# Second feed-forward product as 2x2 block products, its steps interleaved with the first product's

## The edit

The second product is cut into 2x2 blocks too: a pair of neighbouring blocks of `G`, the two column halves, and 256 output rows, with 7 multiplications. Its eleven pairs are taken in three chunks of 4, 4 and 3 pairs, and each chunk with four groups of 256 rows gives 12 steps a layer, which are put in between the 22 steps of the first product (`STEP`); all 34 go through the same machinery of sums, copies and low parts. A step of the second product multiplies by the norm factor (chunks 0 and 1) and adds to `XT`. The operands B11, T1, B21, B22, T4, T3, T2 of each pair are made from the gate's PSUM set by ScalarE and VectorE (`g_...`), and the set is free when they are done (`pg_free`). For the first 16 row blocks the norm factor is left off one of the two factors, and ScalarE copies that one out of PSUM where VectorE multiplied. The diff, cut to its core (loads, ring addresses, the start of the next stage and the removed plain product are left out):

```diff
+STEP = (ups(0, 9) + [x for m in range(4) for x in downs(0, m) + ups(9 + m, 10 + m)] + ups(13, 17)
+        + [x for m in range(3) for x in downs(1, m) + ups(17 + m, 18 + m)] + ups(20, 22) + downs(1, 3) + downs(2, 0, 1, 2, 3))
+NST = len(STEP)
+CHUNK = [(0, 4), (4, 4), (8, 3)]
+AT_STEP = {x: n for n, x in enumerate(STEP)}
+PHASES = [("in0", 10, 20), ("out0", 4, 8), ("up0", 0, 2 * NST),
...
-LATE = KF - 4
 PE_SEQ = [(0, "A11"), (0, "S1"), (0, "S2"), (0, "A12"), (0, "S3")]
-for _p in range(1, KF):
+for _p in range(1, NST):
     PE_SEQ += [(_p, "A11"), (_p - 1, "A22"), (_p - 1, "S4")] + [(_p, _o) for _o in ("S1", "S2", "A12", "S3")]
-PE_SEQ += [(KF - 1, "A22"), (KF - 1, "S4")]
+PE_SEQ += [(NST - 1, "A22"), (NST - 1, "S4")]
 HI_SEQ = [(0, _o) for _o in ("A11", "S1", "S3", "S2", "A12")]
 LO_SEQ = list(HI_SEQ)
-for _p in range(KF):
+for _p in range(NST):
...
+        _q += [(_p + 1, "A11")] * (_p + 1 < NST) + [(_p, "S4")]
+        _q += [(_p + 1, "A12"), (_p + 1, "S1")] * (_p + 1 < NST)
...
+        G_PLACE = {"B11": 0, "T1": 1, "B21": 2, "B22": 3, "T4": 4, "T3": 5, "T2": 6}
+        LAST_PAIR = {0: (FB, FBR, 8), 7: (FB, FBR, 10), 2: (FB, FBR, 0), 9: (FB, FBR, 2), 4: (FB, FBR, 4),
+                     6: (BL, BLR, 3), 11: (BL, BLR, 0), 12: (BL, BLR, 1), 13: (BL, BLR, 2),
+                     1: (FB, FBR, 9), 3: (FB, FBR, 1), 5: (FB, FBR, 5), 8: (FB, FBR, 11), 10: (FB, FBR, 3)}
+
+        def g_block(j, i, count=1, raw=False):
+
+            if j < 10:
+                return (GPR if raw else GP)[:, j % 6, i:i + count, :]
+            high, plain_view, at_block = LAST_PAIR[i]
+            x = plain_view if raw else high
+            if len(x.shape) == 4:
+                return x[:, at_block // 4, at_block % 4:at_block % 4 + count, :]
+            return x[:, at_block:at_block + count, :]
+
+        def one_block(j, i, raw=False):
+
+            return g_block(j, i, 1, raw).rearrange("p a c -> p (a c)")
+
+        def g_part(j, name, n):
+
+            return one_block(j, G_PLACE[name] + 7 * n)
...
+            def product(p, op, qs=None):
+                par, other, nq = (U0[name] + p) % 2, OTHER[op], blocks(p)
+                what = STEP[p]
                 bank = M[:, 2, 0:HALF] if op in ("S2", "S3", "A22") else PG[:, par, int(op in ("S1", "S4")), 0:HALF]
                 wh, wl = home(WH, l, op), home(WL, l, op)
-                for q in qs:
+                for q in range(nq) if qs is None else qs:
                     if p == 0:
                         pe.wait_ge(b_ok.sem, 16 * l + 4 * q + {"B11": 1, "T1": 2, "B21": 3, "B22": 3}.get(other, 4))
+                    if what[0] == "down":
+                        j = CHUNK[what[1]][0] + q
+                        if what[2] == 0:
+                            pe.wait_ge(gp_ok.sem, 2 * KF * l + 4 * j + NO_OF_PAIR[other])
                     for n, w in ((0, wh), (1, wh), (0, wl)):
-                        mm = pe.matmul(bank, w[:, q * P:(q + 1) * P], x_part(other, n, q),
+                        x = x_part(other, n, q) if what[0] == "up" else g_part(j, other, n)
+                        mm = pe.matmul(bank, w[:, q * P:(q + 1) * P], x,
                                        start=op in ("A11", "S1", "S2") and q == 0 and n == 0 and w is wh,
-                                       stop=op in ("A12", "A22", "S4") and q == 3 and w is wl,
+                                       stop=op in ("A12", "A22", "S4") and q == nq - 1 and w is wl,
                                        skip_group_check=True)
-                if q == 3:
+                if q == nq - 1:
                     (tile_done if op in ("A12", "S4") else u_prod).on(mm)
...
-                    elif p - 2 < LATE:
-                        pe.wait_ge(g_ready.sem, G0[f"down{l}"] + p - 1)
                     else:
-                        pe.wait_ge(t_gate.sem, KF * l + p - 1)
+                        pe.wait_ge(pg_free.sem, NST * l + p - 1)
                 if op == "S2" and p:
-                    pe.wait_ge(tile_out.sem, U0[name] + 2 * p + 1)
+                    pe.wait_ge(m_free.sem, NST * l + p)
...
+        def scaled_late(p):
+
+            return p < 2 * CHUNK[2][0]
...
+            def lower_rows(p):
+
+                what, Y, rows = STEP[p], turn(p)[1], M[:, 2:4, 0:HALF]
                 wait_product(dve, l, p, "A22")
+                if what[0] == "up":
+                    tile_out.n += 1
+                    u_add.n += 1
+                    dve.tensor_tensor(Y, Y, X1[:, :], ALU.add).then_inc(u_add.sem, 1)
+                    if p == 0:
+                        rstd(1)
+                    dve.wait_ge(u_add.sem, u_add.now)
+                    if scaled_late(what[1]):
+                        dve.sem_inc(tile_out.sem, 1)
+                    else:
+                        m_free.on(dve.tensor_tensor(halves(TB[:, :]), rows, halves(RSTD[:, :]), ALU.mult))
+                        dve.sem_inc(tile_out.sem, 1)
+                    return
                 u_add.on(dve.tensor_tensor(Y, Y, X1[:, :], ALU.add))
-                if p == 0:
-                    rstd(1)
                 dve.wait_ge(u_add.sem, u_add.now)
-                tile_out.on(dve.tensor_tensor(halves(TB[:, :]), M[:, 2:4, 0:HALF], halves(RSTD[:, :]), ALU.mult))
-
-            def gate_rows(p):
+                down_rows(p, 2 * what[2] + 1, rows, m_free)
+
+            def down_rows(p, m, rows, free):
+
+                x = halves(XT[:, m, :])
+                if STEP[p][1] < 2:
+                    vec.on(dve.tensor_tensor(rows, rows, halves(RSTD[:, :]), ALU.mult))
+                    dve.wait_ge(vec.sem, vec.now)
+                dve.wait_ge(tile_out.sem, tile_out.now)
+                free.n += 1
+                tile_out.on(dve.tensor_tensor(x, x, rows, ALU.add))
+                dve.wait_ge(tile_out.sem, tile_out.now)
+                dve.sem_inc(free.sem, 1)
+
+            def upper_rows(p):
                 Z, both = turn(p)[2], sets((U0[name] + p) % 2)
                 wait_product(dve, l, p, "S4")
-                tile_out.on(dve.tensor_tensor(Z, Z, U2, ALU.add))
-                dve.wait_ge(tile_out.sem, tile_out.now)
-                u_scaled.on(dve.tensor_tensor(both, both, halves(RSTD[:, :]), ALU.mult))
+                if STEP[p][0] == "up":
+                    tile_out.on(dve.tensor_tensor(Z, Z, U2, ALU.add))
+                    dve.wait_ge(tile_out.sem, tile_out.now)
+                    u_scaled.on(dve.tensor_tensor(both, both, halves(RSTD[:, :]), ALU.mult))
+                else:
+                    vec.on(dve.tensor_tensor(Z, Z, U2, ALU.add))
+                    dve.wait_ge(vec.sem, vec.now)
+                    down_rows(p, 2 * STEP[p][2], both, pg_free)
...
+            def g_even(p):
+
+                j, (e0, _, e1) = STEP[p][1] // 2, turn(p)
+                gp_wait(j, 1)
+                gp_raw.on(dve.tensor_tensor(e1, one_block(j, 12, True), e0, ALU.subtract))
+                dve.wait_ge(gp_raw.sem, gp_raw.now)
+
+            def g_even_low(p):
+
+                j = STEP[p][1] // 2
+                gp_wait(j, 2)
+                gp_ok.on(dve.tensor_tensor(g_block(j, 7, 2), sets((U0[name] + p) % 2), g_block(j, 0, 2).bitcast(F32),
+                                           ALU.subtract))
+                dve.wait_ge(gp_ok.sem, gp_ok.now)
+                dve.sem_inc(pg_free.sem, 1)
+                pg_free.n += 1
+
+            def g_t2(p):
+
+                j, (_, _, o1) = STEP[p][1] // 2, turn(p)
+                t2 = one_block(j, 13, True)
+                gp_raw.on(dve.tensor_tensor(t2, o1, t2, ALU.subtract))
+
+            def g_odd(p):
+
+                j, (o0, _, o1) = STEP[p][1] // 2, turn(p)
+                gp_wait(j, 3)
+                gp_ok.on(dve.tensor_tensor(g_block(j, 9, 2), sets((U0[name] + p) % 2), g_block(j, 2, 2).bitcast(F32),
+                                           ALU.subtract))
+                t3 = one_block(j, 12, True)
+                dve.tensor_tensor(t3, o1, t3, ALU.subtract)
+                dve.wait_ge(gp_raw.sem, gp_raw.now)
+                gp_raw.on(dve.tensor_tensor(one_block(j, 11, True), o0, one_block(j, 13, True), ALU.subtract))
+                dve.wait_ge(gp_raw.sem, gp_raw.now)
+                dve.sem_inc(pg_free.sem, 1)
+                pg_free.n += 1
+
+            def g_t2_low(p):
+
+                j = STEP[p][1] // 2
+                gp_wait(j, 4)
+                gp_ok.on(dve.tensor_tensor(one_block(j, 13), one_block(j, 13, True), one_block(j, 6).bitcast(F32), ALU.subtract))
+
+            def g_t34_low(p):
+
+                j = STEP[p][1] // 2
+                gp_wait(j, 5)
+                gp_ok.on(dve.tensor_tensor(g_block(j, 11, 2), g_block(j, 11, 2, True), g_block(j, 4, 2).bitcast(F32),
+                                           ALU.subtract))
+
...
+            for p in range(NST + 1):
                 if p:
                     u3(p - 1)
                     if p == 1:
                         dve_sum(dve, l, p, "S3")
-                    if p < KF:
```

(251 more changed lines are left out.)

195 lines of the change are left out of this document (72 added, 123 removed).

## The computation

```python
def swiglu(x, w_in, w_out):          # x: 520 x 1024, w_in: 1024 x 5632, w_out: 2816 x 1024
    a, b = jnp.split(x @ w_in, 2, axis=-1)
    return (jax.nn.silu(a) * b) @ w_out

for layer in range(2):
    ...
    xp = xp + swiglu(rmsnorm(xp, norm_ffn[layer]), w_ffn_in[layer], w_ffn_out[layer])
    xs = xs + swiglu(rmsnorm(xs, norm_ffn[layer]), w_ffn_in[layer], w_ffn_out[layer])
```

## Where the time went without the edit

| | us |
|---|---|
| median of 3 runs | 1315.72 (1315.66 to 1319.29) |
| span of the profiled execution | 1315.0 |
| TensorE (PE) busy | 1268.5 (96%), 10530 matmuls |
| VectorE (DVE) busy | 722.0 (55%) |
| ScalarE (ACT) busy | 648.4 (49%) |
| GpSimd (POOL) busy | 812.9 (62%) |
| feed-forward of layer 1: steps of the first product, then the second, by the chain of waits | 968.6 to about 1166, about 1183 to 1302 |

### Profiler output for the unedited kernel

The page is one execution under the profiler, slowest core; times in us unless marked ns, Lnnn a source line. Parts: engine busy times, 40 slices in busy tenths (PEclk is TensorE's granted clock), DMA queues, the critical chain, the costliest instruction groups (busy, mean ns, idle before and its releaser), DMA issues. The chain is left out here.

```text
span 1315.0 us, 27442 instructions
## 1 busy us (share of the span) xinstructions
PE 1268.5 (96%) x10530; PEld 1188.0 (90%) x10530; DVE 722.0 (55%) x1215; ACT 648.4 (49%) x1160; POOL 812.9 (62%) x703
## 2 busy tenths in 40 slices
PE   6999999999999999999999998989999999999997
PEld 6999999999999999999987555657999999999997
DVE  5448587777776222221746777654877777761112
ACT  5412367776775333311223566643677767753332
POOL 7435358888888666644411554541588888886662
PEclk8999999999999999999999999999999999999999
DMA  5222223343333333335875042031233433423331
GB/s 185 97 90 72 98 65 98 102 123 98 97 110 86 88 88 88 118 97 147 204 153 105 18 139 70 1 89 33 65 97 106 120 98 97 114 82 90 98 98 65
DMA packets 211067, 127.87 MB, mean 97 GB/s; under 512 B 31868, under 2 KB 206004, under 8 KB 210958
## 3 DMA queue, kind: packets, MB, share of 16 engines
q1 hardware_dynamic: 210958, 126.40, 34.6%
HBM read 117.82 MB, written 5.38 MB: 94 GB/s over the span
## 5 line engine op out<-in xcount | busy, mean ns | idle before, releaser
L2205 POOL TENSOR_TENSOR WL<-WR,WH 128x512 fp32r<-128x512 f32 x236 | 318.6, 1382 | 272.5 <-ACT WH L537 272.5
L477 PE MATMUL PG<-G,WH 128*128 128x260 f32 x1856 | 298.7, 283 | 3.2 <-POOL WL L2205 3.2
L477 PEld LDWEIGHTS PG<-G,WH 128*128 128x128 f32 x1856 | 253.2, 188 | 5.8 <-POOL WL L2205 5.4
L537 ACT ACTIVATE WH<-WR 128x2048 fp32r<-128x2048 f32 x59 | 112.9, 1914 | 285.4 <-PE PG L477 249.7
L477 PE MATMUL PG<-H,WH 128*128 128x260 f32 x1312 | 216.8, 287 | 5.9 <-POOL WL L2205 3.8
L862 PE MATMUL M<-HB,WH 128*128 128x260 f32 x1056 | 196.4, 284 | 3.4 <-DVE TA L912 2.1
L477 PEld LDWEIGHTS PG<-H,WH 128*128 128x128 f32 x1312 | 181.1, 190 | 7.4 <-POOL WL L2205 3.9
L477 PE MATMUL PG<-G,WL 128*128 128x260 f32 x928 | 186.8, 282 | 0.0
L714 POOL TENSOR_TENSOR WL<-WR,WH 128x512 fp32r<-128x512 f32 x132 | 170.2, 1302 | 20.6 <-ACT WH L706 20.6
L862 PEld LDWEIGHTS M<-HB,WH 128*128 128x128 f32 x1056 | 162.4, 188 | 5.4 <-POOL WL L714 3.2
L1345 POOL TENSOR_SCALAR PB<-PB,ST,GT 128x512 f32<-128x512 f32 (+3 forms) x128 | 80.5, 639 | 124.8 <-DVE ST L1803 124.4
(11 more groups left out here) (291 smaller groups left out, 2405.4 us busy)
## 6 DMA issues: line engine op xcount, KB each, us to landing
WR<-in_w_ffn_in SPq DMA_DIRECT2D x88, 512.0 KB, 4.7
WR<-in_w_in SPq DMA_DIRECT2D x32, 512.0 KB, 4.6
WR<-in_w_ffn_out SPq DMA_DIRECT2D x32, 384.0 KB, 4.0
WR<-in_w_ffn_out SPq DMA_DIRECT2D x32, 320.0 KB, 3.3
WR<-in_w_in SPq DMA_DIRECT2D x18, 256.0 KB, 4.0
WR<-in_w_out SPq DMA_DIRECT2D x8, 512.0 KB, 3.9
PST<-in_cache_kv SPq DMA_DIRECT2D x32, 128.0 KB, 2.3
WR<-in_w_out SPq DMA_DIRECT2D x16, 256.0 KB, 5.1
```

The source lines that it names most:

```text
L477: mm = pe.matmul(PG[:, par, hf, 0:HALF], w, x, start=(first and at_k == 0 and n == 0), stop=(last and at_k == nk - 1 and n == 2))
L537: w_hi.on(act.activation(WH[:, b, :], WR[:, b, :], ACT.Copy))
L2205: low = pool.tensor_tensor(WL[:, b, c:c + 512], WR[:, b, c:c + 512], WH[:, b, c:c + 512].bitcast(F32), ALU.subtract)
```

## Forecast, written ahead of the run

TensorE was taken to set the pace at about 119.7 ns a matmul. From 1315.7 us, minus 31.6 for fewer matmuls, plus 13 for odd steps and 5 for layer ends, came 1302 us, 8 times in 10 within 1283 to 1332.

## Timing with the edit

The kernel now needs 2.5% more time.

The change made the kernel slower: 1350.18 us (1349.67 to 1350.46) against 1315.7, an estimated ratio of 1.025 with a 95% interval of 1.0236 to 1.0265. The forecast was 1302 (1283 to 1332).

The account below looks back on a forecast made before the run.

Parts of the forecast that it names:

- The gain: Second product: 924 matmuls a layer instead of 1056, at 0.1197 us each, take 31.6 us off the path.
- The place: Odd first-product steps: VectorE's added operand work falls between an addition and product A22 of the next step.
- The size: Odd steps: 7.5 us of VectorE work against 6.99 us, estimated 0.6 us waiting in each of 22, 13 us.
- The ends: Ends of both layers: a longer chain (an addition, copies, squares of about 0.7 us each), about 5 us together.
- The way named as the strongest to a slower time: VectorE gaps, ScalarE copy waits and the 1.51 us subtraction cost a step pair 2.4 us, 53 in all: 1342 us.

## Review

### Why the prediction was wrong

It argued that 264 fewer matmuls at 119.7 ns take 31.6 us away, that VectorE's new work in 22 odd steps (the second of each pair of gate row blocks, in whose wake the second product's operands are made) gives back 13 us, and the longer ends of the layers 5. By the distances between the same addition of VectorE's (U3) in one step and the next, 40.9 us were given back in the steps and 30.6 at the ends, and 7.2 won at the old hand-over between the two products.

1. The gain fits, but was not measured alone. With three VectorE operations of the odd steps and seven of eight additions of squares left out, the kernel took 1307.2 us, below the 1316.0 that the kernel before took in 13 runs beside it, and about 23 us above the 1284.1 that the gain alone would leave (1315.7 - 31.6).

2. The place was right: in an odd step one of the seven products, A22, waits for VectorE's addition U3, which must first read the PSUM bank that A22 adds to. The size failed: 0.6 us a step, 13 us, was put in for what measured 40.9 us over both layers (the steps up to the last chunk took 313.2 and 312.7 us where TensorE alone needs 292.5), 40.9 / 22 = 1.86 us for each odd step with its even neighbour. This is the main cause of the slowdown. Shown: issuing one 260-column subtraction later on VectorE, with no work left out, brought 1350.2 down to 1328.2 us; cutting three operations of the odd steps brought it to 1318.8.

3. How the term came out too small: the durations of 13 operations were added up, 7.5 us, and set against the 6.99 us that TensorE left. The chain took 8.32 us from the addition behind the product S4 to A22. Left out were the waits inside the chain: 0.15 and 0.42 us for ScalarE, 0.26 us between dependent operations (ahead of L706, behind the release of the PSUM set) and 0.14 from U3 to A22; about 0.5 us by which neighbouring operations overlap stand against them. And the subtraction with both operands in SBUF was put at 0.75 us, half of the 1.51 of a 520-column one; 20 of the 22 took 1.15 to 1.18, the other two 1.02 and 1.03. The 1.51 was itself a mean of unlike durations. In the kernel before (ns, shortest / median / longest):

```profile
L957 DVE TENSOR_TENSOR G<-GR,G x8: 700/1780/1795, 422.2 to 1181.9; 128x520 fp32r<-128x520 f32 x8
```

The other subtraction with two SBUF operands, expected at 1.51 us, took 0.69 while GpSimd was idle. So what such an operation costs was not a matter of its width alone. Beyond the 1.33 us that this chain costs in the odd step, about 0.2 us fell in the even one, where TensorE waited for the PSUM set; the prediction had no term for that.

4. The ends were put at 5 us and came to about 30 (last chunks 14.5, last additions 1.9, the projection behind layer 0 11.5, the end of the span 2.7), less 7.2 of the old hand-over. The sum of squares, which the old product had spread over 8 tiles of 132 x 0.1197 = 15.8 us each, falls into four steps of 7.5 us or behind them. Leaving out seven of eight additions gave 11.1 us back. In layer 0's last steps two low parts of the new rows, 2.96 us together, stand in the same chain; their share was not tried. About 5.8 us of the projection go, by the trace, to the norm's matmul, which now stands in the middle of the second tile where it stood behind the first; this was not tried either, so the cause of the larger part of this term is not shown.

5. The way named as the strongest to a slower time, 1342 us, was half of the right mechanism: gaps and copies do stand in that chain, but the 1.51 us subtraction that it feared took 0.69, and the one that ran long was the 260-column one (1.16 us where 0.75 was put in). It put 53 us on the steps, where 40.9 were measured, and left the ends at 5; that its sum comes near 1350 is in part luck. Its chance lay within the 0.28 for any slower time.

### What to carry to other kernels

When TensorE is 100% busy, matmuls that go are worth their pace only while every other chain keeps up; so follow, step by step, the serial chain on the engine that feeds it, from the product that starts it to the product that waits for it, and count the waits between operations too. A busy share says nothing here: VectorE held TensorE up at 77%. First try the order: an operation whose result is needed late should not stand ahead of one for which the next product waits (22 us for one operation moved).

### What the runs showed of the hardware

A VectorE subtraction with both operands in SBUF, issued while a piece of GpSimd's runs, ended just behind that piece here, and not after the 0.42 us that it took with GpSimd idle. In the change the 260-column one runs from 1021.68 to 1022.84 while GpSimd's piece runs from 1021.26 to 1022.56; in the kernel with the subtraction moved:

```profile
1012.23 0.52 DVE L1016 TENSOR_TENSOR GP<-GPR,GP 128x260 fp32r<-128x260 f32 x1
```

```profile
1011.17 1.29 POOL L691 TENSOR_TENSOR WL<-WLR,WH 128x512 fp32r<-128x512 f32 x1
```

Here GpSimd's piece ends at 1012.46, the subtraction at 1012.75. All 22 in the change, and 20 of the 22 in the moved kernel, end 0.28 to 0.31 us after GpSimd's piece. In the other two of the moved kernel GpSimd was idle, and they took 0.42 us:

```profile
991.56 0.42 DVE L1016 TENSOR_TENSOR GP<-GPR,GP 128x260 fp32r<-128x260 f32 x1
```

The 520-column one at 1024.76, while GpSimd was idle, took 0.69 us. Those with one operand in PSUM took 0.70 us with and without a GpSimd piece beside them (L986 at 1010.12, during a piece from 1009.21 to 1010.51; L1002 at 1019.44). The Trainium skill, "SBUF — State Buffer", section "Who interferes with whom", says that a VectorE instruction with two SBUF inputs contends with a GpSimd instruction that reads SBUF, and that the order of issue, not the shape of the operation, decides which of the two blocks. The trace agrees: each time the subtraction was issued second, and it ended 0.28 to 0.31 us behind the piece.

The granted clock was 0.50 (1.2 GHz) between 570 and 580 us of the change, behind a wait of TensorE of 3.46 us for the additions of squares; four matmuls that took 0.64 us together took 1.07 there. With seven of eight additions left out that wait was gone and the mean from 567 to 577 us was 0.86 instead of 0.63; behind the wait of 3.98 us that remained, four matmuls again took 1.07.
